# The sum of squares of an RMSNorm, taken chunk by chunk inside the residual loops before it

## What was changed

The squares and the ones-matmuls are issued in another place. Behind the residual addition of every chunk in the loops over w_o and ffn_down, one square and one ones-matmul of this chunk follow, and the latter accumulates in a PSUM bank that is held over the whole loop, one for each tile of 512 tokens. The norm behind such a loop starts with the square root. The first norm of each pass has no loop before it: it computes its statistics itself, now for both tiles before the first square root. What is computed stays the same.

```diff
--- before.py
+++ after.py
@@ -539,22 +539,27 @@
                     in1=wap.unsqueeze(2).to_broadcast([128, ntaps, 128]), op=ALU.mult),
                     reads=[b_ident, b_pp, b_dpl], writes=[dg.b])
 
-            def rmsnorm_to(l, gcol, shcol, dst_fn, dst_bufs, dst_buf_fn=None, torder=None):
-                for t in (torder if torder is not None else range(NT)):
-                    ps = ps_pool.alloc()
-                    sqs = []
-                    pairs = []
-                    for c in range(8):
-                        sq = tmp_pool.alloc()
-                        sqb = sq.t[:, :].bitcast(BF16)[:, 0:512]
-                        act(sqb, xT[:, c, tsl(t)], AF.Square, R=[b_xT[c][t]], W=[sq.b])
-                        sqs.append(sq)
-                        pairs.append((onesb[:, :], sqb))
-                        if len(sqs) == 4:
-                            pass
-                    mm(ps, pairs, R=[b_ident] + [s_.b for s_ in sqs])
-                    for s_ in sqs:
-                        tmp_pool.free(s_)
+            def stats_begin():
+                return {"ps": [ps_pool.alloc() for _ in range(NT)], "n": [0] * NT}
+
+            def stats_add(st, c, t):
+                sq = tmp_pool.alloc()
+                sqb = sq.t[:, :].bitcast(BF16)[:, 0:512]
+                act(sqb, xT[:, c, tsl(t)], AF.Square, R=[b_xT[c][t]], W=[sq.b])
+                mm(st["ps"][t], [(onesb[:, :], sqb)], R=[b_ident, sq.b], start=(st["n"][t] == 0), stop=(st["n"][t] == 7))
+                st["n"][t] += 1
+                tmp_pool.free(sq)
+
+            def rmsnorm_to(l, gcol, shcol, dst_fn, dst_bufs, dst_buf_fn=None, torder=None, st=None):
+                order_ = list(torder) if torder is not None else list(range(NT))
+                if st is None:
+                    st = stats_begin()
+                    for t in order_:
+                        for c in range(8):
+                            stats_add(st, c, t)
+                assert all(n_ == 8 for n_ in st["n"])
+                for t in order_:
+                    ps = st["ps"][t]
                     rs = tmp_pool.alloc()
                     act(rs.t[:, :], ps.t[:, :], AF.Sqrt, bias=ceps, scale=1.0 / D, R=[ps.b, b_const], W=[rs.b])
                     ps_pool.free(ps)
@@ -635,7 +640,8 @@
                 S.phase = kind + str(l) + ":norm1"
                 rmsnorm_to(l, lambda c: der[:, c:c + 1], lambda c: modT[:, c:c + 1],
                            lambda c, t: hT[:, c, tsl(t)], b_hT,
-                           torder=((1, 0) if (not P and l == 0) else None))
+                           torder=((1, 0) if (not P and l == 0) else None), st=pend["st"])
+                pend["st"] = None
 
                 S.phase = kind + str(l) + ":geluzg"
                 for g in (2, 3):
@@ -1013,6 +1019,7 @@
 
                 next(mgen, None)
                 S.phase = kind + str(l) + ":wo"
+                st2 = stats_begin()
                 for hh in range(2):
                     slot = w_get(tag + "wo%d" % hh)
                     for t in range(NT):
@@ -1024,11 +1031,12 @@
                             stt(xT[:, m, tsl(t)], ps.t[:, :], der[:, 16 + m:17 + m], xT[:, m, tsl(t)], ALU.mult, ALU.add,
                                 R=[ps.b, b_der, b_xT[m][t]], W=[b_xT[m][t]])
                             ps_pool.free(ps)
+                            stats_add(st2, m, t)
                     w_free(slot)
 
                 S.phase = kind + str(l) + ":norm2"
                 rmsnorm_to(l, lambda c: der[:, 8 + c:9 + c], lambda c: modT[:, 24 + c:25 + c],
-                           lambda c, t: hT[:, c, tsl(t)], b_hT)
+                           lambda c, t: hT[:, c, tsl(t)], b_hT, st=st2)
                 S.phase = kind + str(l) + ":ffnup"
                 ntap = len(ffn_taps)
                 fstate = {}
@@ -1096,6 +1104,7 @@
                 for _ in mgen:
                     pass
                 S.phase = kind + str(l) + ":ffndown"
+                pend["st"] = stats_begin()
                 for hh in range(2):
                     dsl = [w_get(tag + "down%d_%d" % (hh, kg)) for kg in range(3)]
                     for t in range(NT):
@@ -1107,15 +1116,17 @@
                             stt(xT[:, m, tsl(t)], ps.t[:, :], modT[:, 40 + m:41 + m], xT[:, m, tsl(t)], ALU.mult, ALU.add,
                                 R=[ps.b, b_modl[l], b_xT[m][t]], W=[b_xT[m][t]])
                             ps_pool.free(ps)
+                            stats_add(pend["st"], m, t)
                     for s_ in dsl:
                         w_free(s_)
 
+            pend = {"st": None}
             for l in range(DEPTH):
                 layer(l)
             S.phase = kind + ":final"
             yview = R1[:, 0:16384].bitcast(F32).rearrange("p (c t) -> p c t", c=8)
             rmsnorm_to(0, lambda c: pg[:, c:c + 1], None, lambda c, t: yview[:, c, tsl(t)], None,
-                       dst_buf_fn=r1f_bufs)
+                       dst_buf_fn=r1f_bufs, st=pend["st"])
             ydst = yP if P else yS
             S.op("sp", lambda h: [h.dma_start(out=ydst, in_=yview[:, :, 0:NTOK])],
                  reads=[b for c in range(8) for t in range(NT) for b in r1f_bufs(c, t)], dma_buf=b_out)
```

## The program it belongs to

```python
def rmsnorm(x, g):
    xf = x.astype(F32)
    y = xf * lax.rsqrt(jnp.mean(xf * xf, axis=-1, keepdims=True) + EPS)
    return (y * g.astype(F32)).astype(x.dtype)

def trunk_layer(x, cond, h0, p, grid_rows):
    ...
    h = rmsnorm(x, p["norm1_g"]) * (1 + sc1) + sh1
    z = h @ p["w_in"]
    ...                                          # four parallel token mixers, merged by gates
    x = x + g1 * (merged @ p["w_o"])             # w_o: 1024 x 1024

    h2 = rmsnorm(x, p["norm2_g"]) * (1 + sc2) + sh2
    uf = h2 @ p["ffn_up"]
    ...                                          # depthwise conv, gelu(ff_a) * ff_v
    x = x + g2 * ((gelu(ff_a) * ff_v) @ p["ffn_down"])   # ffn_down: 2816 x 1024
    ...

# after both layers
y_prompt = rmsnorm(xp, final_g)
y_sample = rmsnorm(xs, final_g)
```

## Where the time went without the edit

| | before |
| --- | --- |
| time, median of 3 runs (lowest to highest) | 3454.08 us (3451.05 to 3454.98) |
| profiled execution: its own time; span of the slowest core | 3455.4 us; 3453.8 us |
| spans of the 8 cores | 3438.1 to 3453.8 us |
| TensorE busy | 2775.1 us (80% of the span) |
| ScalarE / VectorE / GpSimd busy | 1164.8 / 1117.5 / 1005.1 us |
| TensorE's share of the chain that ended last | 73% |
| squares of xT on ScalarE | 120, 70.9 us busy |
| matmuls with the matrix of ones | 168 (120 of them for these norms), 60.4 us busy, 182.2 us idle before them |

### One profiled run, no edit

One profiled execution on the slowest core, in us unless ns is written; L12 is line 12 of the kernel. 1 busy time (PEld: TensorE's weight loads), 2 busy tenths in 40 slices (PEclk: granted clock), 3 DMA queues, 4 the chain that ended last, 5 costly groups with the idle time before them and its releaser, 6 DMA issues.

```text
span 3453.8 us, 36959 instructions; the slowest of 8 cores (3438.1 to 3453.8 us)
## 1 busy us (share of the span) xinstructions
PE 2775.1 (80%) x12048; PEld 1214.0 (35%) x12048; DVE 1117.5 (32%) x1518; ACT 1164.8 (34%) x1722; POOL 1005.1 (29%) x887
## 2 busy tenths in 40 slices
PE   5658989767879756589796999977669979699995
PEld 2223334322334322244343444433224434244442
DVE  1253232234242225623235221122653134411212
ACT  0472232165222158821322211115872142311112
POOL 2132438122528203203112444201220401244410
PEclk9869999877999978899898999988779989899997
DMA  9919699744597641163044222143044224322111
GB/s 177 124 18 144 89 125 142 93 72 67 80 122 95 82 99 25 25 98 61 13 66 57 37 37 34 25 58 50 13 64 76 44 37 67 44 37 35 29 29 49
DMA packets 268042, 228.02 MB, mean 66 GB/s; under 512 B 21200, under 2 KB 257232, under 8 KB 267728
## 3 DMA queue, kind: packets, MB, share of 16 engines
q0 software_dynamic: 262496, 212.16, 44.4%
q1 hardware_dynamic: 5360, 13.51, 1.2%
HBM read 431.46 MB, written 6.32 MB: 127 GB/s over the span
## 4 chain that ended last, share of the span: by engine, by line
PE 73%; ACT 11%; issue 5%; DVE 5%; DMA 4%; POOL 1%; ACTq 0%; SPq 0%; DVEq 0%; POOLq 0%
PE ps L297 72%; ACT tmp L275 3%; DMA ws<-w_mod 3%; DVE tmp L279 2%; ACT L275 2%; ACT tmp L274 2%; ACT R L275 1%; DVE tmp L561 1%; DMA ws<-ffn_down 1%; ACT ut L274 1%; ACT pad L274 1%; ACT pad L275 1%; ACT hT L275 1%; POOL dg L536 1%; DMA xT<-xS 0%
## 5 line engine op out<-in xcount | busy, mean ns | idle before, releaser
L297 PE MATMUL ps<-hT,ws 128*128 128x512 bf16 x5568 | 1264.6, 387 | 93.6 <-ACT hT L275 85.9
L297 PEld LDWEIGHTS ps<-hT,ws 128*128 128x128 bf16 x5568 | 552.5, 100 | 784.1 <-issue 157.4
L297 PE MATMUL ps<-pad,dg 128*128 128x512 bf16 x2856 | 686.2, 398 | 174.2 <-ACT pad L274 141.2
L297 PE MATMUL ps<-R,ws 128*128 128x512 bf16 x2456 | 558.2, 388 | 76.6 <-DMA ws<-ffn_down 42.2
L297 PEld LDWEIGHTS ps<-pad,dg 128*128 128x128 bf16 x2856 | 282.3, 100 | 552.2 <-issue 240.1
L297 PEld LDWEIGHTS ps<-R,ws 128*128 128x128 bf16 x2456 | 242.8, 99 | 386.3 <-issue 111.0
L275 ACT ACTIVATE tmp<-ps,dpl 128x512 f32<-128x512 f32 x318 | 212.9, 683 | 406.2 <-PE ps L297 401.8
L536 POOL TENSOR_TENSOR dg<-identb,ppt 128x384 bf16<-128x384 bf16 (+2 forms) x224 | 304.4, 1377 | 0.1
L274 ACT ACTIVATE pad<-ps 128x512 bf16<-128x512 f32 x228 | 135.4, 600 | 399.4 <-PE ps L297 342.6
L306 POOL DMA_DIRECT2D ws<-w_in x72 | 63.9, 890 | 664.6 <-PE ps L297 664.5
L275 ACT ACTIVATE tmp<-ps,ppt 128x512 f32<-128x512 f32 (+1 forms) x190 | 128.0, 688 | 382.2 <-PE ps L297 373.3
(11 more groups left out here) (131 smaller groups left out, 1962.6 us busy)
## 6 DMA issues: line engine op xcount, KB each, us to landing
ws<-w_in POOLq DMA_DIRECT2D x72, 1024.0 KB, 11.0
ws<-ffn_up POOLq DMA_DIRECT2D x88, 512.0 KB, 8.1
ws<-w_mod POOLq DMA_DIRECT2D x24, 1024.0 KB, 21.0
ws<-ffn_down POOLq DMA_DIRECT2D x16, 1024.0 KB, 9.1
ws<-lru_out POOLq DMA_DIRECT2D x8, 1024.0 KB, 12.0
ws<-w_o POOLq DMA_DIRECT2D x8, 1024.0 KB, 9.3
ws<-ffn_down POOLq DMA_DIRECT2D x8, 768.0 KB, 8.7
xT<-xS SPq DMA_DIRECT2D x16, 256.0 KB, 17.2
```

Of the source, the lines that this page charges most:

```text
L297: ins = h.matmul(ps.t[:, :] if not isinstance(ps, tuple) else ps[1], lhsT=l, rhs=r, start=(start and i == 0), stop=(stop and i == n - 1))
```

## Forecast, written ahead of the run

The prediction took TensorE to bound the w_o and ffn_down loops, with VectorE and ScalarE off its path. It summed 3454 + 174 + 10 - 32 - 6 + 20 = 3620 us, range 3580 to 3690.

## On the chip

New time over old: 1.046, so slower.

The changed kernel takes 3614.08 us (median) against 3454.76 us for the kernel before, a ratio of 1.046 (95% interval 1.0448 to 1.0471), or 159 us more. The profiled execution of the changed kernel had spans of 3592.2 to 3617.1 us on its cores.

The account below looks back on a forecast made before the run.

Parts of the forecast that it names:

- The wait, 92 times 1.89 us, 174 us added: w_o and ffn_down loops: TensorE waits 1.89 us for addition and square behind 92 of 96 chunks, 174 us added.
- A late VectorE at the start of w_o loops, 10 us: Start of a w_o loop: VectorE is still behind with the gating, estimated at 10 us added.
- The clock, 20 us: w_o loops, about half idle: a third of 48 chunks at half speed would be about 27 us; 20 us counted.
- The fall that the prediction started from: TensorE before the change: four matmuls took 1.03 us after 2.05 us idle, the next four 1.86 us after 1.57 more.
- The saving in the four pass S norms, 32 us: Second tile of four S norms: 4.25 us of squares and 3.77 us of wait go, 8.0 us each, 32 us saved.
- 7 closing ones-matmuls off the path in the four pass P norms, 6 us: Four P norms: 7 of 8 closing ones-matmuls leave the path, 1.5 us each, 6 us saved.
- The other outcome named, 3416 us: In the loops TensorE takes up the next chunk while the ones-matmul waits; only savings remain, 3416 us; faster had chance 0.03.

## Review

### Why the prediction was right

The forecast was 3620 us, between 3580 and 3690; the kernel took 3614.08 us. The main cause of the slowdown is that each of the 96 chunks of the w_o and ffn_down loops now ends with a ones-matmul in TensorE's queue that needs this chunk's addition (0.75 us, VectorE) and square (0.63 us, ScalarE), while the next chunk's matmuls stand behind it. TensorE loses 1.89 us at each of the 88 places where another chunk of the same loop follows. The eight loops grew from 360.8 to 550.7 us (medians of six cores). With that operand replaced by a constant the kernel took 0.9956 of the time before (0.9904 to 1.0008), and with the true operand but the ones-matmul issued two chunks later 0.9973 (0.9919 to 1.0026), where the changed kernel takes 1.046. So the mechanism was forecast rightly; that the total is only 6 us off is in part luck, since several terms were off in both directions.

Term by term, what the prediction said and what the traces show:

- **The wait, 92 times 1.89 us, 174 us added: the size of one was right, the count slightly high.** The spacing of chunks rose from 1.73 to 3.83 us, of which 0.216 is the ones-matmul and 1.89 the wait. That the size fits to the digit is chance: 1.89 us was the idle time at a loop's end, while in the loops the idle time is 1.73 us (up to 1.85 in pass P) and about 0.16 us more is lost with each stop. And 88 waits lie between a loop's matmuls, not 92: the last of each loop, in pass S too, falls behind the loop. It added nothing there: from the end of a pass S loop to the next square root it took 2.9 us, and 3.1 before. 88 x 1.89 is 166 us.
- **A late VectorE at the start of w_o loops, 10 us: somewhat high.** In the pass S w_o loops the first wait is 5.07 us in place of 1.73, so 3.3 us twice, 6.7 us; in the pass P loops it is 1.74 us, no more than the later ones.
- **The clock, 20 us: too high.** The prediction let a third of the w_o chunks run at half speed. In the w_o loop of pass S, layer 1, core 0, the granted clock was 1.00 over the 54 us in which TensorE sat idle 1.73 us of every 3.83, and it was 1.00 over 50 us of the ffn_down loop of layer 0. It was 0.51 for the 10 us behind the 5.07 us wait, where two chunks took 3.62 and 3.51 us instead of 1.89. The two chunks are spaced 5.73 and 5.62 us, together 3.7 us more than later ones, in two loops 7.4 us. (On two of the six cores the fall in layer 0 lasted 3.4 us and met one chunk.) The fall that the prediction started from came behind waits of 2.05 and 1.57 us with TensorE busy 1.03 us between them; in the loops it is busy 2.1 us between waits of 1.73.
- **The saving in the four pass S norms, 32 us: right, but not owed to the fusion.** These norms went from 123.2 to 92.5 us, 30.7 less. With nothing fused, but the statistics of both tiles issued ahead of the first square root and each ones-matmul right behind its square, they took 92.8 us, and the kernel 0.993 of the time before (0.9883 to 0.9977).
- **7 closing ones-matmuls off the path in the four pass P norms, 6 us: wrong as a gain.** The square root did come 1.6 us sooner behind each pass P loop (3.6 instead of 5.2 us after the loop's end on core 0). But the ones-matmuls now run inside the loops, 0.216 us each: with their operand replaced by a constant a pass P w_o loop took 15.5 us at a granted clock of 1.00, against 14.0. The prediction put this at nothing, and this is the step that failed. It also holds for pass S, where 15 ones-matmuls add 3.2 us to each loop. In all, 88 of them add 19 us inside the loops. And behind the two pass P w_o loops VectorE's 8 multiplies took longer, 6.44 us instead of 4.97 and 6.25 instead of 5.33, so that the three pass P norms ahead of another stage lost 2.8 us and not 4.9.
- **Left out: the first norm of pass S.** It has no loop before it, but the new order makes the first tile's root wait for the other tile's squares, and so for loads still under way. From the last landing to the first matmul it takes 22.4 us instead of 15.8, and the ledger has 6.0 us for the whole stretch between the passes. Tile by tile, with nothing fused, it took 12.7 us.
- **Also left out: the wait for ffn_down weights in pass P took up a part.** The ffn_down loop of pass P, layer 1 grew by 11.35 us on core 0, not by 14.7, with its wait for a load down from 12.03 to 9.11 us.

The errors nearly cancel. For the loops the prediction added 174 + 10 + 20 = 204 us, and they grew by 189.9; it took off 38 us, and the norms behind loops lost 33.5; the 6.0 us between the passes and the 9.5 us by which the rest got shorter, with a cause that stays open, are not in it. On core 0 the loops grew by 190.8 us: 166 of waits, 19 of ones-matmuls, 6.7 and 7.4 at the starts of the pass S w_o loops are 199, and about 8 of that was taken up by load waits in the ffn_down loops, by the difference.

The other outcome named, 3416 us if TensorE could go on with the next chunk while the ones-matmul waits, did not happen: no matmul of the next chunk starts before the ones-matmul in any of the loops' rows. The Trainium skill, PSUM — Partial Sum Buffer, section "Engine vs sequencer instructions", says that matmuls start and complete in program order; these traces agree, with 1.73 us of idle before each ones-matmul and the next chunk 0.21 us behind it.

The two clock levels fit as well. The Trainium skill, TensorE: Matmul & The Clock Gate, section "What's actually happening", gives 1.2 and 2.4 GHz; 8 matmuls here took 3.62 us at a granted clock of 0.51 and 1.89 us at 1.00.

### What to carry to other kernels

Before fusing a small dependent matmul into a loop of large ones, follow the detour of its operand through the other engines and compare it with the matmuls issued ahead of it: if none are, the whole detour (1.89 us here) is paid at every step, and issuing it two steps later removed it. Then ask whether the saving needs the fusion at all: here issuing both tiles' statistics before the first square root, each ones-matmul right behind its square, gave all of it (139.2 us for the seven norms, 138.9 with the fusion, 172.4 before). Count, too, the small matmul itself in its new place: 0.216 us, 88 times. And a helper changed for the fused case changes its other callers too: the unfused norm at the start of pass S got 6.6 us longer behind its last load.

### What was not expected of the hardware

TensorE kept a granted clock of 1.00 for 54 us while idle for 1.73 of every 3.83 us, and was at 0.51 for 10 us behind a single wait of 5.07 us. On one core the same happened in a w_o loop of pass P, behind a wait of 3.79 us: two chunks took 3.57 and 3.28 us. Switching the accumulation between two PSUM banks after every 8 matmuls had no price: 9 matmuls took 1.95 us, 0.216 us each, as in an unbroken run.
